# Two HGRN scans in one loop, and head 0 of the next tile ahead of the convolution tail

## The edit

`m_head` makes both products first, and then one loop does forward step k and backward step 7-k in turn (`hgrn_recur2`). The load of the boundary state, the `vtok` projection and head 0's projections and element work move into `tile_start`, which for the next tile is called between the HGRN output's normalisation and the convolution tail. All four `vtok` copies are on ScalarE. The four Ln activations stand ahead of `conv_mm`.

```diff
+    def hgrn_recur2(h, bf_, bb_, sl):
...
+        for k in range(8):
+            c = k
...
+            S.op("dve", lambda: nc.vector.scalar_tensor_tensor(out=Gf2[:, h, dst, :], in0=Gf2[:, h, src, :], scalar=dprev,
+                                                              in1=pc, op0=ALU.mult, op1=ALU.subtract),
...
+            if c < 7:
+                S.op("pool", lambda: nc.gpsimd.tensor_scalar(out=Sbf[:, 0, c + 1, :], in0=Gf2[:, h, dst, :],
...
+            c = 7 - k
...
+            S.op("pool", lambda: nc.gpsimd.tensor_scalar(out=Sbf[:, 1, c, :], in0=Sb2[:, h, src, :],
...
+            S.op("dve", lambda: nc.vector.scalar_tensor_tensor(out=Sb2[:, h, dst, :], in0=Sb2[:, h, src, :],
...
+    def tile_start(l, i):
+        started.add(i)
+        S.dma("sbld", lambda: nc.sync.dma_start(out=Sb2[:, :, 0, :], in_=sbnd_d[i].rearrange("p (h v) -> p h v", h=4)),
+              reads=(("sbnd", i),), writes=tuple(("Sb", h, 0) for h in range(4)))
+        for tg in range(4):
+            b = proj_tm(tg, C_I, 512)
+            S.op("act", lambda: nc.scalar.copy(out=vtok[:, tg, :], in_=ps[b][:]), reads=(PS(b),), writes=("vtok",))
+            ps_free(b)
+        pq = e_proj(l, 0)
+        e_elem(l, 0, pq)
...
     def pass2_tile(l, src_d, dst_d, i):
         t0 = i * T
+        if i not in started:
+            tile_start(l, i)
...
-        for tg in range(4):
-            b = proj_tm(tg, C_I, 512)
...
         def m_head(h):
...
             bf_ = hgrn_state_mm(h, 0, sl)
-            hgrn_fwd_recur(h, bf_, sl)
             bb_ = hgrn_state_mm(h, 1, sl)
-            hgrn_bwd_recur(h, bb_, True, sl)
+            hgrn_recur2(h, bf_, bb_, sl)
...
-        pq = e_proj(0)
-        e_elem(0, pq)
-        pq = e_proj(1)
+        pq = e_proj(l, 1)
         conv_in(0)
-        e_elem(1, pq)
+        e_elem(l, 1, pq)
...
-        cbanks = conv_mm(T)
         for h in range(4):
             rb, rk = rbuf[h]
             S.op("act", lambda: nc.scalar.activation(out=rb, in_=ps[mb[h]][:], func=AF.Ln,
...
             ps_free(mb[h])
+        cbanks = conv_mm(T)
...
+        if i + 1 < NT:
+            tile_start(l, i + 1)
         conv_tail(l, T, cbanks)
```

More of the change, by code:

```diff
@@ L610, in hgrn_fwd_recur @@
             ps_free(bb)
+    def hgrn_recur2(h, bf_, bb_, sl):
+        CPf = CPf2[:, sl]
+        DB = DB2[:, sl]
+        S.op("pool", lambda: nc.gpsimd.tensor_scalar(out=Sbf[:, 0, 0, :], in0=Gf2[:, h, 0, :], scalar1=dcar[:, h:h + 1],
+                                                    scalar2=1.0, op0=ALU.mult, op1=ALU.mult),
+             reads=(("Gf", h, 0), ("dcar", h)), writes=(("Sbf", 0, 0),))
+        pf = pb = 0
+        for k in range(8):
+            c = k
+            pc, pres = Pchunk(bf_, c)
+            src, dst = pf, 1 - pf
+            dprev = dcar[:, h:h + 1] if c == 0 else CPf[:, c * 64 - 1:c * 64]
+            S.op("dve", lambda: nc.vector.scalar_tensor_tensor(out=Gf2[:, h, dst, :], in0=Gf2[:, h, src, :], scalar=dprev,
+                                                              in1=pc, op0=ALU.mult, op1=ALU.subtract),
+                 reads=(("Gf", h, src), ("dcar", h), ("CPf", sl), pres), writes=(("Gf", h, dst),))
+            pf = dst
+            if c < 7:
+                S.op("pool", lambda: nc.gpsimd.tensor_scalar(out=Sbf[:, 0, c + 1, :], in0=Gf2[:, h, dst, :],
+                                                            scalar1=CPf[:, c * 64 + 63:c * 64 + 64], scalar2=1.0,
+                                                            op0=ALU.mult, op1=ALU.mult),
+                     reads=(("Gf", h, dst), ("CPf", sl)), writes=(("Sbf", 0, c + 1),))
+            c = 7 - k
+            pc, pres = Pchunk(bb_, c)
+            src, dst = pb, 1 - pb
+            S.op("pool", lambda: nc.gpsimd.tensor_scalar(out=Sbf[:, 1, c, :], in0=Sb2[:, h, src, :],
+                                                        scalar1=DB[:, c:c + 1], scalar2=1.0, op0=ALU.mult, op1=ALU.mult),
+                 reads=(("Sb", h, src), ("DB", sl)), writes=(("Sbf", 1, c),))
+            S.op("dve", lambda: nc.vector.scalar_tensor_tensor(out=Sb2[:, h, dst, :], in0=Sb2[:, h, src, :],
+                                                              scalar=DB[:, c:c + 1], in1=pc, op0=ALU.mult,
+                                                              op1=ALU.subtract),
+                 reads=(("Sb", h, src), ("DB", sl), pres), writes=(("Sb", h, dst),))
+            pb = dst
+        assert pf == 0 and pb == 0
+        S.op("dve", lambda: nc.vector.tensor_copy(out=dcar[:, h:h + 1], in_=CPf[:, T - 1:T]),
+             reads=(("CPf", sl),), writes=(("dcar", h),))
+        for bb in bf_ + bb_:
+            ps_free(bb)
@@ L784, in pass1_tile, with e_proj, e_elem @@
                 hgrn_dir_elem(l, h + 2, 1, pz[h + 2], None, False, h % 2)
+    started = set()
+    def e_proj(l, h):
+        Pq = proj_fm(C_Q // 128 + h)
+        for d_, c0 in ((0, C_FF), (1, C_FB)):
+            Pz = proj_fm(c0 // 128 + h)
+            S.op("act", lambda: nc.scalar.activation(out=tA[:, d_, :], in_=ps[Pz][:], func=AF.Tanh, scale=0.5),
+                 reads=(PS(Pz),), writes=(("tA", d_),))
+            ps_free(Pz)
+        return Pq
+    def e_elem(l, h, Pq):
+        hgrn_elem2(l, h, Pq, h % 2)
+        ps_free(Pq)
+    def tile_start(l, i):
[8 more added lines that the diff above has]
+        e_elem(l, 0, pq)
     def pass2_tile(l, src_d, dst_d, i):
         t0 = i * T
-        S.dma("sbld", lambda: nc.sync.dma_start(out=Sb2[:, :, 0, :], in_=sbnd_d[i].rearrange("p (h v) -> p h v", h=4)),
-              reads=(("sbnd", i),), writes=tuple(("Sb", h, 0) for h in range(4)))
+        if i not in started:
+            tile_start(l, i)
         def conv_in(j):
@@ L883, in pass2_tile @@
             ps_free(Pgt)
[L885 to L896, removed]
         def m_head(h):
@@ L946, in m_head @@
             ps_free(b)
-        pq = e_proj(0)
-        e_elem(0, pq)
-        pq = e_proj(1)
+        pq = e_proj(l, 1)
         conv_in(0)
-        e_elem(1, pq)
+        e_elem(l, 1, pq)
         conv_in(1)
         m_head(0)
-        pq = e_proj(2)
+        pq = e_proj(l, 2)
         sgu_in(0)
         sgu_in(1)
-        e_elem(2, pq)
+        e_elem(l, 2, pq)
         sgu_bv(0)
@@ L961, in pass2_tile @@
         m_head(1)
-        pq = e_proj(3)
+        pq = e_proj(l, 3)
         sgu_bv(2)
         sgu_bv(3)
-        e_elem(3, pq)
+        e_elem(l, 3, pq)
         nxt = (lambda tg: prep_hT(src_d, i + 1, (tg,))) if i + 1 < NT else (lambda tg: None)
@@ L1025, in layer @@
         prep_hT(src_d, 0)
+        started.clear()
         for i in range(NT):
```

## What the kernel has to compute

```python
for l in range(2):
    p = rmsnorm(x, norm_g[l]) @ w_in[l]              # 1024 -> 4096 columns, split in 11
    y_a = conv_branch(...)   # GLU, depthwise conv of width 31, LayerNorm, silu, pointwise, gate
    y_b = sgu_branch(...)    # gelu(u) * (w_s @ LayerNorm(gelu(v)) + b) * gate, chunks of 128
    y_c = hgrn_branch(...)   # 4 heads: gated recurrence forward + the same backward, rmsnorm, gate
    x = x + concat(y_a, y_b, y_c) @ w_out[l]
y = rmsnorm(x, final_norm_g)
# one HGRN step over a chunk of 64 positions, state 128 x 128 of a head:
state = exp(b_last) * state + (k * exp(b_last - b))^T v
```

## Where the time went without the edit

| what | value |
|---|---|
| profiled execution, own time | 9936.26 us |
| its span, slowest core (core 6) | 9935.1 us |
| spans of the 8 cores | 9862.9 to 9935.1 us |
| granted TensorE clock, mean of the cores | 0.688 to 0.694 |
| TensorE matmul busy | 4706.9 us (47%) |
| VectorE busy | 4077.7 us (41%) |
| GpSimd busy | 3004.1 us (30%) |
| ScalarE busy | 2314.4 us (23%) |
| chain that ended last | PE 31%, DVE 27%, issue 14%, POOL 11%, ACT 10%, DMA 5% |

### Its profile

One profiled execution on the slowest core, in us unless ns is written; L12 is line 12 of the kernel. 1 busy time (PEld: TensorE's weight loads), 2 busy tenths in 40 slices (PEclk: granted clock), 3 DMA queues, 4 the chain that ended last, 5 costly groups with the idle time before them and its releaser, 6 DMA issues.

```text
span 9935.1 us, 92592 instructions; the slowest of 8 cores (9862.9 to 9935.1 us)
## 1 busy us (share of the span) xinstructions
PE 4706.9 (47%) x26616; PEld 2403.7 (24%) x26616; DVE 4077.7 (41%) x6426; ACT 2314.4 (23%) x3546; POOL 3004.1 (30%) x4993
## 2 busy tenths in 40 slices
PE   1444455555555554454234454444444444444444
PEld 0222222222222222222112222222222222222222
DVE  1333444444444444444223344444444444444444
ACT  2333222222222222222123322222222222222221
POOL 2333322222222333323133333223333233333323
PEclk9666677666666776677666667767667677666666
DMA  4111000000000000000211110000000000000000
GB/s 113 47 48 44 16 31 32 31 31 28 25 32 27 27 27 27 27 27 25 83 62 48 43 34 26 27 27 27 27 27 27 27 27 27 27 27 27 27 25 16
DMA packets 128920, 335.99 MB, mean 34 GB/s; under 512 B 16866, under 2 KB 52384, under 8 KB 128416
## 3 DMA queue, kind: packets, MB, share of 16 engines
q1 hardware_dynamic: 128416, 330.07, 10.4%
HBM read 254.53 MB, written 75.50 MB: 33 GB/s over the span
## 4 chain that ended last, share of the span: by engine, by line
PE 31%; DVE 27%; issue 14%; POOL 11%; ACT 10%; DMA 5%; DVEq 1%; SPq 0%; POOLq 0%; ACTq 0%
PE ps L375 11%; PE ps L388 5%; PE ps L620 4%; DVE sb_RC L512 4%; DVE sb_Sb L578 3%; DVE sb_Gf L597 3%; DVE sb_Eb L527 3%; PE ps L731 3%; ACT sb_xs L414 3%; PE ps L423 3%; DVE sb_tA L694 2%; DMA sb_xres<-x1s 2%; DVE sb_Am L917 2%; POOL sb_QK L489 2%; DMA sb_xin<-w_in 2%
## 5 line engine op out<-in xcount | busy, mean ns | idle before, releaser
L375 PE MATMUL ps<-sb_hT,sb_Wi 128*128 128x512 bf16 x7680 | 1878.1, 409 | 184.2 <-DVE sb_xres L736 148.1
L375 PEld LDWEIGHTS ps<-sb_hT,sb_Wi 128*128 128x128 bf16 x7680 | 791.1, 104 | 1233.5 <-issue 564.6
L423 PE MATMUL ps<-sb_cbf,sb_xs 128*128 128x128 bf16 x2048 | 258.9, 306 | 1722.3 <-ACT sb_xs L414 1722.3
L578 DVE SCALAR_TENSOR_TENSOR sb_Sb<-sb_Sb,sb_DB,ps 128x128 f32<-128x128 f32 x2048 | 710.5, 347 | 384.8 <-POOL sb_Sbf L574 135.8
L554 PE MATMUL ps<-sb_vtok,sb_kT 64*128 64x128 bf16 x3072 | 244.0, 293 | 1254.6 <-ACT sb_kT L543 1199.0
L388 PE MATMUL ps<-sb_Wi,sb_hT 128*128 128x512 bf16 (+1 forms) x3072 | 669.4, 381 | 42.7 <-ACT sb_hT L430 42.7
L423 PEld LDWEIGHTS ps<-sb_cbf,sb_xs 128*128 128x128 bf16 x2048 | 198.1, 137 | 1774.2 <-issue 1774.2
L927 PE MATMUL ps<-sb_Am,sb_vtok 128*128 128x128 bf16 x512 | 147.1, 287 | 963.9 <-DVE sb_Am L917 963.9
L731 PE MATMUL ps<-sb_Wo,sb_yT 128*128 128x512 bf16 (+1 forms) x2080 | 515.1, 414 | 31.3 <-DVE sb_yT L710 31.3
L602 POOL TENSOR_SCALAR sb_Sbf<-sb_Gf,sb_CPf 128x128 bf16<-128x128 f32 x896 | 332.2, 371 | 637.2 <-DVE sb_Gf L597 549.1
L414 ACT ACTIVATE sb_xs<-sb_xin,sb_sm 128x1024 bf16<-128x1024 f32 x256 | 293.8, 1147 | 970.0 <-POOL sb_sm L411 954.7
(11 more groups left out here) (142 smaller groups left out, 8376.7 us busy)
## 6 DMA issues: line engine op xcount, KB each, us to landing
sb_xin<-x SPq DMA_DIRECT2D x128, 512.0 KB, 4.2
sb_xin<-x1s SPq DMA_DIRECT2D x128, 512.0 KB, 3.8
sb_xin<-w_in SPq DMA_DIRECT2D x64, 512.0 KB, 4.4
sb_xres<-x SPq DMA_DIRECT2D x63, 512.0 KB, 4.4
x1s<-sb_xres SPq DMA_DIRECT2D x63, 512.0 KB, 3.0
sb_xres<-x1s SPq DMA_DIRECT2D x63, 512.0 KB, 4.3
y<-sb_xres SPq DMA_DIRECT2D x63, 512.0 KB, 2.9
sb_xin<-w_out SPq DMA_DIRECT2D x16, 512.0 KB, 4.2
```

What stands on the lines that cost most here:

```text
L375: i = nc.tensor.matmul(ps[b][:], lhsT=Wi[:, kc, fc * 128:(fc + 1) * 128], rhs=hT[:, kc, :], start=(kc == 0), stop=(kc == 7))
L423: i_ = nc.tensor.transpose(out=pbf[:, kc * 128:(kc + 1) * 128], in_=xs[:, kc * 128:(kc + 1) * 128], identity=IDB)
L578: S.op("dve", lambda: nc.vector.scalar_tensor_tensor(out=Sb2[:, h, dst, :], in0=Sb2[:, h, src, :], scalar=DB[:, c:c + 1], in1=pc, op0=ALU. ...
```

## Timing with the edit

Change in run time: +2.1%.

The changed kernel takes 10126.91 us (median of 11 runs, 10093.88 to 10237.35) against 9932.91 us before (10 runs, 9879.52 to 9987.1): a ratio of 1.0206, 95% interval 1.0166 to 1.0246. It is slower, by about 2%; the interval leaves open on which side of 2%. The forecast was 10080 us, in a range of 9890 to 10210.

A forecast was written before the change was run, and what follows sets the result against it. Each tile was taken to have one stretch without TensorE (convolution tail) and one TensorE fills. Moved work +10 us a tile (+7 in layer 1), interleave -2.5: (8.5 - 2.5) x 30 = +180, so 10080 us, range 9890 to 10210.

The forecast's parts named there:

- The delay of the tail: Convolution tail, each tile: starts later by 12.7 us of matmuls plus 13 us of head 0's work minus 3, 23 us.
- The shorter refill: Output projection to head 1's element work, filled by TensorE: 56 of 217 matmuls leave it, saving 12.7 us a tile.
- The interleave: Recurrences in the heads: alternating steps removes waits of 0.17 us, saving some 0.6 us a head, 2.5 a tile.
- The sum: Whole kernel: (8.5 - 2.5) x 30 tile boundaries = +180 us, so 10080 us, slower by 1.8%.
- estimate of +7 for the prefetch in layer 1: Layer 1's output projection: final norm holds VectorE longer, TensorE refills later, so +7 us a tile against +10 otherwise.
- The way to the other side: Output projection's DMA waits: TensorE finishes gates and head 1 under them, saving 25 us a boundary; kernel near 9800 us.

## Looking back

### Why the prediction's sum came out near, and which of its terms did not

The main cause of the measured +2.06% is where the prefetch (the next tile's `vtok` projection and head 0's projections and element work) stands. It is issued ahead of the convolution tail, the stretch mostly of VectorE and ScalarE work behind the convolution's matmuls. So in layer 0 the tail starts 24.7 us after these matmuls instead of 3.0 and is itself 1.1 us longer, while the refill behind it (the matmuls of the output projection and the next tile's start) is only 12.6 us shorter. Undoing the interleave of the recurrences left the loss (1.0276). Issuing the same prefetch ahead of the convolution's matmuls instead of behind them took 10.2 us out of each tile period in layer 0 (245.7 to 235.5 us), down to what the kernel has with the interleave and no prefetch.

- **The delay of the tail, forecast as 12.7 + 13 - 3 = 23 us.** Measured in layer 0: 21.7 us in the start of the tail and 1.1 in its length, 22.9 by the unrounded times. The cause was right; that the sum is right to 0.1 us is luck, as two errors in it cancel. The matmuls that hold the tail are 10.4 us and not 12.7: the last eight run beside the first tanh. Two table loads of 1.28 us were not in the sum at all; they come because the tanh of the prefetch now stands between a logarithm and exponential before it and another pair in the tail. With head 0's two tanh replaced by a copy, both loads went and the period was 3.4 us shorter. The element work, forecast as 13 us, measured 12.9.
- **The shorter refill, forecast as 12.7 us.** Measured: 12.6 us (47.9 to 35.3). The reason given, that it is simply 56 matmuls less of a full TensorE and that the element work saves nothing there, is only partly borne out. With `vtok` alone moved, 32 matmuls of 6.9 us gave back 3.6 us: in the timeline the adds that wait for the `xres` loads, the gates and head 0's scan on VectorE then end the stretch. The period was 242.6 us against 235.5 without that move (the interleave in both), so 7 us of the loss come with the `vtok` matmuls alone, with no element work moved and no table load added. Only when head 0 left as well did TensorE's matmuls set its length again, 35.36 of 35.4 us.
- **The interleave, forecast as 2.5 us a tile.** This is the term that was mis-sized: in the changed kernel it is worth 0.1 us a tile in layer 0 and 0.8 in layer 1, by the periods with and without it. The heads did get shorter, by 2.5 us in the medians of 13 tiles of layer 0 on core 5 with the interleave alone, but not by 0.6 each: heads 0, 2 and 3 by 0.1 to 0.3 us, and head 1, where the forward steps waited for GpSimd until both products were there, by 1.8. In the three, the reason that the prediction gave holds and costs more than it allowed. VectorE runs in order, so the forward steps stop at the first backward step until the second product is there (1.9 us in head 0), and the other fifteen take 0.38 us each; by the rows that the prediction worked from that saves 0.3 to 0.4 us and not 0.6. Then the matmuls behind the heads ran at a lower granted clock (0.80 against 0.90, 0.93 against 0.98) and took back 1.6 us in the tile that was read. Why the clock was lower was not tried. With the interleave alone cores 0 to 3, at equal clock, were about 60 us faster over the whole kernel, where 75 were forecast.
- **The sum, forecast as +180 us.** Core 5's span grew from 9886.6 to 10085.6 us, 199 us or 6.6 a boundary, against 6.0 forecast; the medians grew by 194 us. That it is so near is luck again: with the recurrences one after the other the span was 10100.9 us, so the prefetch cost 214 us, where 8.5 x 30 = 255 were forecast, and the interleave gave back 15, where 75 were forecast. Layer 0 forecast at 7.5 us a boundary, measured 8.4 (its last tail starts at 4877.49 instead of 4751.56 us, over 15 boundaries); layer 1 forecast at 4.5, and what is left for it is 4.9. Its estimate of +7 for the prefetch in layer 1 agrees with the periods (253.2 to 260.2 with the prefetch alone), but the refill there is only about 14 us shorter, and not 16; the rest was in the heads' stretch.
- **The way to the other side** was that TensorE, freed of the moved work, would run ahead under the output projection's waits and save 25 us. The stretch stayed full of matmuls (35.36 of 35.4 us) and was 12.6 us shorter.

On the table loads: the Trainium skill, "ScalarE: Activation LUTs", section "What ACT_TABLE_LOAD costs", states about 1283 ns for a load and about 1380 ns of drain with it, 2.66 us a switch. The load is 1283 ns in all 124 cases of the changed kernel, but no such drain is seen: it starts 0.1 us after the matmul that ScalarE waited for, and a copy in place of head 0's two tanh saved 3.4 us for two switches, not 5.3. The measurement decides.

### What to carry to other kernels

Work that is moved forward to fill an idle engine fills it only if it is issued behind the instructions that the waiting chain needs, on every in-order engine that both use; ahead of them it delayed that chain here by 21.7 us and gave back 12.6. So before a prefetch is placed, look for a stretch where the other engine is the busy one: here the same call a few lines earlier hid 13 us of VectorE work under 13.4 us of matmuls. That took the loss away; it did not make a gain in layer 0, where the period was 235.5 us with the prefetch there and without any. And list which function tables the moved ScalarE work needs and between which others it lands.

### What the runs showed of the hardware

- With the two recurrences interleaved, and nothing else changed, matmuls behind them ran at a lower granted clock: 24 matmuls of 512 columns took 6.86 instead of 5.98 us at 0.80 instead of 0.90, after a head that was 1.7 us shorter. Ahead of them the clock stood at its lower level (0.50) in both kernels, with TensorE busy for 3.49 of 12.7 us before and 3.40 of 10.9 us interleaved.
- The 32 matmuls of vtok took 6.91 us behind the convolution, 216 ns each, at a granted clock of 1.00, the upper level of 2.4 GHz. Ahead of the convolution, behind a stretch at 0.50 in which TensorE was busy for 7.27 of 19.5 us, they took 7.98 us at 0.87. The Trainium skill, "TensorE: Matmul & The Clock Gate", section "Wait — 56ns, not 53.3ns?", gives one matmul of 512 columns as 426.7 ns at 1.2 GHz and 215.7 ns at 2.4 GHz; the 216 ns agree.
- Independent snapshots on GpSimd run close behind each other: the interleaved ones of 0.37 us start 0.35 us apart, with a gap of 0.18 us before every fourth in one head, where the sequential steps of VectorE, each waiting for a snapshot, were 0.52 us apart.
